# The second layer's gathers take nine ring buffers in place of five

**Profiler page.** The page is one execution under the profiler, slowest core; times in us unless marked ns, Lnnn a source line. Parts: engine busy times, 40 slices in busy tenths (PEclk is TensorE's granted clock), DMA queues, the critical chain, the costliest instruction groups (busy, mean ns, idle before and its releaser), DMA issues.

```text
span 491.2 us, 5097 instructions; the slowest of 8 cores (482.5 to 491.2 us)
## 1 busy us (share of the span) xinstructions
PE 371.6 (76%) x1898; PEld 145.1 (30%) x1898; DVE 233.7 (48%) x496; ACT 91.2 (19%) x239; POOL 71.0 (14%) x95
## 2 busy tenths in 40 slices
PE   2767999999989787778867886397765268777765
PEld 0212475734482331212211121123352122222221
DVE  0064126789777235565466632305136186544443
ACT  2110110224230121131113111200013014111111
POOL 4000000000000003123232330001003023333330
PEclk9789877886557767568695766579978655555555
DMA  8999999999999999999999999999999959999993
GB/s 232 338 344 332 345 335 349 344 330 345 344 355 301 337 346 341 344 347 338 339 315 332 342 337 348 342 350 318 333 344 331 339 187 311 330 344 339 342 343 146
DMA packets 23101, 160.30 MB, mean 326 GB/s; under 512 B 2564, under 2 KB 2948, under 8 KB 4260
## 3 DMA queue, kind: packets, MB, share of 16 engines
q1 hardware_dynamic: 12708, 86.32, 51.9%
q0 software_dynamic: 9648, 69.21, 41.4%
q10 hardware_dynamic: 720, 4.44, 2.6%
HBM read 159.83 MB, written 0.13 MB: 326 GB/s over the span
## 4 chain that ended last, share of the span: by engine, by line
DMA 35%; PE 32%; issue 24%; DVE 5%; ACT 2%; SPq 1%; POOL 1%; POOLq 0%; ACTq 0%; DVEq 0%
DMA ring<-uv,index 26%; DMA ring<-mod_t 7%; PE PS L850 5%; PE PS L561 4%; PE PS L606 3%; DVE ring L1397 3%; DMA ring<-uv,halves 2%; PE PS L690 2%; PE PS L663 2%; PE PS L837 2%; PE PS L743 2%; PE PS L736 1%; PE PS L722 1%; PE PS L529 1%; PE PS L719 1%
## 5 line engine op out<-in xcount | busy, mean ns | idle before, releaser
L850 PE MATMUL PS<-ring,coef 128*32 128x256 f32 (+1 forms) x392 | 87.9, 717 | 63.8 <-ACT coef L1082 31.3
L1397 DVE CUSTOM_DVE_ANT_0 ring<-ring,PS 128x1024 f32<-128x1024 f32 x66 | 80.6, 1221 | 112.2 <-DMA ring<-uv,index 101.0
L502 POOL DMA_INDIRECT ring<-uv,index x65 | 61.1, 940 | 339.9 <-DVE index L1338 200.8
L1077 ACT ACTIVATE gelus<-dots 128x1 f32<-128x1 f32 x66 | 13.4, 203 | 182.8 <-DVE dots L1397 182.7
L850 PEld LDWEIGHTS PS<-ring,coef 128*32 128x32 f32 (+1 forms) x392 | 12.6, 139 | 107.7 <-ACT coef L1082 50.7
L837 PE MATMUL PS<-x_rows,pick_two 98*128 98x512 f32 x64 | 37.9, 694 | 0.0
L837 PE MATMUL PS<-x_rows,pick_row 98*128 98x512 f32 x68 | 34.5, 604 | 0.0
L529 PE MATMUL PS<-ring,scol 128*32 128x512 f32 (+1 forms) x192 | 24.7, 639 | 10.1 <-DMA ring<-mod_t 10.1
L837 PEld LDWEIGHTS PS<-x_rows,pick_row 98*128 98x128 f32 x68 | 14.4, 261 | 41.8 <-issue 36.7
L837 PEld LDWEIGHTS PS<-x_rows,pick_two 98*128 98x128 f32 x64 | 15.7, 305 | 24.8 <-issue 23.9
L594 PE MATMUL PS<-big,ones 128*128 128x512 f32 x16 | 12.8, 957 | 12.7 <-ACT big L940 12.7
(11 more groups left out here) (254 smaller groups left out, 433.0 us busy)
## 6 DMA issues: line engine op xcount, KB each, us to landing
ring<-mod_t SPq DMA_DIRECT2D x33, 1024.0 KB, 22.9
big<-cin_t SPq DMA_DIRECT2D x12, 1024.0 KB, 19.8
big<-mod_t SPq DMA_DIRECT2D x11, 1024.0 KB, 22.1
ring<-mod_t ACTq DMA_DIRECT2D x4, 1024.0 KB, 18.8
ring<-wout_t SPq DMA_DIRECT2D x4, 1024.0 KB, 12.2
ring<-wq_t SPq DMA_DIRECT2D x4, 1024.0 KB, 9.8
ring<-cout_t SPq DMA_DIRECT2D x4, 1024.0 KB, 31.6
big<-wq_t SPq DMA_DIRECT2D x4, 1024.0 KB, 31.5
```

The lines of the kernel that those rows point to most:

```text
L502: g.indirect_dma_start(ring[slot][:], None, uv[layer], bass.IndirectOffsetOnAxis(ap=index[:, group, col:col + 1], axis=0))\
L850: ins = mm(PS[rows_ * h:rows_ * h + count, 2, 0:cols], band[:, NT - 1 - col:NT - 1 - col + count], ring[TOKEN_AT[n][0]][:, D + h * cols:D ...
L1077: ch(act(gelus[:, n:n + 1], dots[:, n:n + 1], ACT.Gelu))
L1397: v_.tensor_tensor_reduce(out=first, in0=first, in1=PS[:, b:b + 2, :].rearrange("p b t -> p (b t)"), scale=1.0, scalar=0.0, op0=ALU.mult, ...
```

**Starting point.**

- time, median of 3 runs: 495.0 us (491.66 to 496.39)
- profiled execution: 493.08 us, spans of its cores 482.5 to 491.2 us
- DMA: 160.30 MB, mean 326 GB/s
- busy share of the span (core 7): TensorE 76%, VectorE 48%, ScalarE 19%, GpSimd 14%
- last chain of waits, largest entry: landing of the gathers, 26% of the span

**Computes.**

```python
def peer_ffn(xm, wq, keys, u_tab, v_tab):
    def chunk(xc):
        ...                                   # two key scores, top 16 of each, top 16 of the sums, for 8 heads
        eid = jnp.take_along_axis(cid, pos, axis=-1).reshape(PEER_CHUNK, PEER_HEADS * PEER_TOPK)
        g = jax.nn.softmax(top, axis=-1).reshape(PEER_CHUNK, PEER_HEADS * PEER_TOPK)
        u = jnp.take(u_tab, eid, axis=0)
        a = jax.nn.gelu(jnp.einsum('cd,ced->ce', xc, u), approximate=False)
        coef = (g * a.astype(jnp.float32)).astype(xc.dtype)
        return jnp.einsum('ce,ced->cd', coef, jnp.take(v_tab, eid, axis=0))
```

**Patch.** The buffers from which a gather may choose are widened from the last five to all nine in the second layer. The first layer keeps its five. Everything else in the program (the order of the instructions on each engine, the tiles, the bytes moved) stays; what changes is the buffer of each of the second layer's gathers, and the semaphore and count that it waits for before it is issued.

```diff
@@ def plan():
         n = last + 1
         for t in range(COUNT[layer]):
-            at_tokens.append(take(range(SLOTS - GSLOTS, SLOTS), ("combined", FIRST[layer] + t + 1), n + layer * NT + t))
+            at_tokens.append(take(range(0 if layer else SLOTS - GSLOTS, SLOTS), ("combined", FIRST[layer] + t + 1), n + layer * NT + t))
     return at_tiles, at_tokens
```

**Predicted.** The prediction took the 16 DMA engines, not the number of buffers, to bound the second layer's expert stage: 98 us of transfer as before, minus about 1 us of filled gaps, gives 494.0 us, range 489.5 to 498.0 us.

**Effect.** Slower: a run takes 0.54% more time than it did.

| | before | after |
|---|---|---|
| time, median of 22 runs each | 494.46 us (491.10 to 499.81) | 497.65 us (492.62 to 502.96) |
| ratio to before | | 1.0054, 95% interval 1.0032 to 1.0075 |
| profiled execution | 493.08 us | 496.73 us |
| first gather issued to last dot's start, mean of the 8 cores | 103.4 us | 105.1 us |
| the same, core 7 (slowest in both) | 110.2 us | 111.0 us |

The change costs some 2.7 us (0.0054 x 494.46). The ratio leaves out the slowest executions, after the change three of 22 (500.50 to 502.96 us, in each of them one core alone at 498.6 to 501.0 us), so it is not the quotient of the two medians. The range of the prediction holds the median, but only by its width: the forecast was a small gain, and the interval excludes no change and any gain.

A forecast was written before the change was run, and what follows sets the result against it.

The forecast's parts named there:

- The DMA engines set the pace, one gather costs 3.06 us and nine buffers move the same bytes: Second layer's expert stage: 32 gathers of 1 MB at 343 GB/s take about 98 us, with nine buffers as with five.
- The change removes a gap of 5.6 us on core 7, and little of it will be seen in the time: GpSimd's 14.64 us wait for the first combine goes; the DMA engines' 5.6 us of lost transfer is the most regained.
- One engine lags and its backlog sets the landings, with more buffers as before: At 391 to 395 us, 25 GB/s: one engine of sixteen, never out of work, sets the landings whatever the buffer count.
- Core 3 ends 1.3 us ahead, so a gain on core 7 would hardly be seen: Core 3 has no such gap, so even the full 5.6 us shows as 1 to 2 us of the slowest core.
- The tail, from the last landing to the output, is untouched: After the last gather's landing, up to the output: the change alters nothing there.
- The way to a slower time: Nine open gathers: first landing one to two gathers later, last by 6 us, 501 us; chance 0.10 of over 1% slower.

**Why the forecast of no change was wrong.**

Each gather is split over 16 DMA engines, and its semaphore gets one increment from each; the lag is the time from the first increment to the last. The main cause: with nine gathers open the leading DMA engines run on instead of waiting, so an engine that lags at the start of the stage lags to its end, and every dot waits for the last engine. With nine buffers from the start the time was 0.54% (0.32 to 0.75) above five; with nine buffers but never more than five gathers open it was 0.9997 (0.9965 to 1.0029) of the kernel before, and with five gathers open over the first 16 tokens and nine open only after them 0.9991 (0.9961 to 1.0020). In the profiles the last engine of a gather trailed the first by 4.7 us with nine and 2.6 us with five, over the second half of the stage.

**"The DMA engines set the pace, one gather costs 3.06 us and nine buffers move the same bytes": right.** From the 11th to the 31st gather the median engine's increments came every 3.08 us before and 3.10 us after, and in the mean of the cores the median engine reached the 11th gather 38.1 and 38.0 us after the first issue. Nothing is gained where the engines are already busy.

**"The change removes a gap of 5.6 us on core 7, and little of it will be seen in the time": the gap went, and came back at the other end.** Around 390 to 405 us the DMA share rose from 0.52, 0.62 and 0.75 to 0.96, 0.98 and 1.02, and the median engine of core 7 reached the 11th gather 38.8 us after the first issue, 5.7 us sooner. But idle DMA time in the 10 us before the landing that the last dot waits for grew from 1.6 to 5.8 us on that core, and from 1.1 to 2.1 us in the mean of the cores. The neighbour paid for the gain as well: core 6 reached its 11th gather after 34.4 us before the change, with core 7 partly idle, and after 38.5 us with the gap filled.

**"One engine lags and its backlog sets the landings, with more buffers as before": this is the step that failed.** The lag was read rightly, though not from 391 us on: from 393 to 396 us core 7 moved 25 GB/s at a DMA share of 0.06, one engine of sixteen. That it would run its course alike in both kernels was not so. The gap in the kernel before was no loss to fill: it was the others waiting, and while they waited the engine behind them went faster. In it the late increments on core 7 came every 2.5 us (third to fifth gather) against 3.07 us in the steady part, and the lag fell from 11.2 us at the second gather to 2.5 us at the ninth. With nine gathers open the others did not wait, and the lag went from 7.3 to 9.6 us over the same gathers. In the mean of the cores the last engine needed 19.8 us from the third gather to the ninth where it had needed 18.1; from the ninth to the last both needed the same, 69.7 and 69.6 us. That difference of 1.7 us is the whole difference of the stage (one profile of each).

The Trainium skill says, in DMA: Bandwidth & Descriptors, section "Why a DMA increments its semaphore by 16 and not by 1", that a DMA's engines finish independently and that only the full 16 means that the data has landed. The traces agree: the 16 increments of one gather lay 1 to 11 us apart, and in the steady part the dot followed the last of them within 0.2 us.

**How five buffers hold the engines together**, as an estimate from numbers of the trace: the buffer of gather i is issued again 3.8 us after dot i begins, and its first increment comes some 6 us after that. A leading engine finds work until 5 x 3.07 = 15.4 us beyond, so it has to wait once it is 15.4 - 3.8 - 6 = 5.6 us ahead. With nine buffers that is 27.6 - 9.8 = 17.8 us, more than any lag seen in the kernels without an added load (11.2 us at most), so nothing holds. An extra load of 254 KB on one engine of each core, issued behind the last weights, tested this: it cost 0.87% with five buffers and 2.56% with nine, and over the second half of the stage the engines were 2.7 us apart with five and 11.6 with nine. The estimate says from when on a leading engine waits; a lag can pass it while it builds up, as the first five or nine gathers wait for no dot. With the load and five buffers the sixth gather was still 10.5 us apart in the mean of the cores and the ninth 4.1; with nine buffers four cores passed 20 us, and there the leading engines did wait: on core 1 the 14th and the 15th gather had their first increments 5.8 and 5.4 us after their issue, as fast as with five buffers.

**"Core 3 ends 1.3 us ahead, so a gain on core 7 would hardly be seen": true, and it cuts the other way.** The time is that of the slowest core, so a lag on a few cores of eight weighs more there: the mean span grew by 1.7 us (487.3 to 489.0), the time by 2.7. In the profile of the change, cores 1 and 7 had the longest lags (7.3 and 10.3 us over the second half) and the longest spans, 493.3 and 494.8 us.

**"The tail, from the last landing to the output, is untouched": right.** From the last landing to the end of the span it was 5.0 us before and 5.2 after, in the mean of the cores. What the change moved is that last landing: at the 31st gather the last increment came 1.7 us after the median one before the change and 3.5 us after it.

**The way to a slower time** ("the engines drift further apart") was near the right mechanism, but stood outside the forecast and with too large a size: 6 us where 2.7 us were measured, under a chance of 0.10 for a loss of over 1%, which didn't come. It spoke of all engines drifting and of a later first landing; what the runs show is that an existing lag isn't worked off. The third gather landed 15.5 us after the first issue before the change and 15.4 us after it.

Open: where the lag comes from, and whether nine open gathers also make it larger at the start. It goes with the load of the gate bias (128 KB in packets of 1 KB, issued by SyncE behind the last weights). Before the change its last recorded increment came at 391.1 to 394.5 us on cores 3, 5 and 7 and by 386.3 us on the other five, and the second gather's increments lay 3.6 to 11.2 us apart on the three and 0.8 to 1.4 us on the five. After the change it came at 392.5 to 403.0 us on cores 1, 3, 6 and 7, three of which had the longest lags. Whether this load holds the engine up or only waits on a slow one was not tested.

**What to carry to other kernels.**

A gap in DMA activity isn't always a gap to fill. In this kernel, where a transfer is split over 16 DMA engines and the consumer waits for the last of them, a ring of five, just deep enough to keep them all busy, also kept them together, while one of nine let the leaders run ahead and moved the idle time to the end. Before deepening a ring in a stage with a DMA share near 1, look at the distance between the first and last increments of one transfer; if depth is needed later in the stage, open it after the lag has been worked off.

**What the hardware showed that was not expected.**

**What one core leaves, its neighbour takes.** Busy time by stretch on core 6, before the change, while core 7 moved 195 and 234 GB/s:

```profile
395.00:400.00 5.00, 3.40 (x16) 1.16 (x15) 4.77 (x14) 1.00 (x4) 1.87 (x2) 0.50 1.01 428
400.00:405.00 5.00, 4.44 (x20) 1.39 (x20) 3.39 (x10) 2.27 (x5) 1.85 (x2) 0.50 1.02 411
```

After the change, while core 7 moved 336 and 350 GB/s:

```profile
395.00:400.00 5.00, 3.90 (x20) 1.21 (x12) 4.64 (x13) 0.61 (x3) 1.54 (x2) 0.50 1.02 337
400.00:405.00 5.00, 4.46 (x20) 1.41 (x20) 2.38 (x11) 2.40 (x6) 1.67 (x3) 0.50 1.01 349
```

So 343 GB/s isn't the most that a core's 16 engines can do, and what one core leaves idle isn't lost to the pair as long as the other still has gathers to fetch. The Trainium skill's HBM Reference, section "Specifications (TRN2)", says that two cores of a domain share its bandwidth, about 358 GB/s each with both streaming and about 425 GB/s for one alone; the 428 GB/s beside 195 agrees.

**A load of 31 partitions went to one DMA engine.** Its semaphore has a single recorded increment (403.57 us on core 1 with five buffers), and its packets of 8 KB went one by one, some 0.75 us apart. With it added, the end of the stage shows a share of 0.06 to 0.10 at 25 to 37 GB/s for 8 us with nine buffers, one engine in sixteen for most of it. The Trainium skill, in DMA: Bandwidth & Descriptors, section "Why a DMA increments its semaphore by 16 and not by 1", says that a load takes the largest number of engines up to 16 that divides its slowest dimension; for a prime 31 that is one, and the trace agrees.

**With the load and nine buffers, one core of each neighbouring pair took much longer than the other.** Spans of four of the cores of that kernel:

```profile
core 4: 490.2 us, clock 0.680
core 5: 498.5 us, clock 0.686
core 6: 491.2 us, clock 0.683
core 7: 498.4 us, clock 0.690
```

Over all eight, on cores 1, 2, 5 and 7 the lag grew to 21 to 24 us, about twice the 12 us of the added load, and those stages took 117 to 118 us, against 107 to 110 us on the other four. With five buffers no core showed this (108 to 112 us). On these four cores 10 to 15 of the 128 packets of 1 KB of the gate bias took over 0.25 us each, and on the other four at most 2 did. Which is cause and which effect, and so why the lag doubled there, stays open.

**The first dots came later than their data.** After the change the first dot of cores 0 to 2 began 5.3 to 5.6 us after the last recorded increment of its gather, of which only 9 or 10 are recorded. On cores 0 and 2 the third gather has all 16, and its dot still came 4.7 and 4.9 us later. By the seventh gather these cores had all but caught up, with the DMA engines busy all along, and the third gather landed no later than before in the mean of the cores. So it cost nothing that can be seen; its cause wasn't looked for.
